# Two buffers in place of one for the carried conv and pool state of a decoder trunk's sample group

**Profile.** How to read it: one execution, slowest core, us unless ns; L and a number is a source line. 1 busy time by engine, 2 the same in 40 slices (tenths; PEclk the granted TensorE clock), 3 DMA queues, 4 the chain that set the end, 5 groups by cost and what they waited for, 6 DMA issues and landing times.

```text
span 14689.2 us, 125225 instructions; the slowest of 8 cores (14546.1 to 14689.2 us)
## 1 busy us (share of the span) xinstructions
PE 9712.8 (66%) x45188; PEld 4685.9 (32%) x45188; DVE 4555.7 (31%) x8316; ACT 1473.0 (10%) x3067; POOL 1518.7 (10%) x1444
## 2 busy tenths in 40 slices
PE   5887677588888477766657667655764554657555
PEld 2333233233333233333323333323332222333322
DVE  1123666411212111266531112111246665111121
ACT  2111000200000111100120000011110002000000
POOL 0111000011111011110101111101110000111100
PEclk9998888798999788887878888878887776888877
DMA  6999777499999699998869999969996775999999
GB/s 101 121 111 106 92 92 92 59 114 114 121 117 114 102 124 130 124 108 100 105 79 126 121 118 126 122 123 124 132 113 83 93 98 64 118 113 126 110 105 145
DMA packets 2719296, 1610.10 MB, mean 110 GB/s; under 512 B 236704, under 2 KB 2706976, under 8 KB 2716064
## 3 DMA queue, kind: packets, MB, share of 16 engines
q0 software_dynamic: 2480640, 1510.04, 87.1%
q1 hardware_dynamic: 238048, 92.06, 3.3%
HBM read 3081.59 MB, written 39.78 MB: 212 GB/s over the span
## 4 chain that ended last, share of the span: by engine, by line
DMA 42%; PE 30%; DVE 17%; issue 5%; ACT 4%; DVEq 1%; ACTq 0%; SPq 0%; POOLq 0%
DMA sb_wb<-w_in_o 18%; PE ps L304 15%; DMA sb_wb<-w_in_e 13%; DVE sb_RG L567 11%; PE ps L317 11%; DMA sb_RG<-stpT 4%; DMA sb_wb<-w_out_o 3%; DVE sb_RG L592 2%; PE ps L440 2%; DMA sb_wb<-w_out_e 2%; PE ps L349 1%; ACT sb_ug L327 1%; DMA sb_RG<-stcT 1%; PE ps L732 1%; DVEq L61 1%
## 5 line engine op out<-in xcount | busy, mean ns | idle before, releaser
L304 PE MATMUL ps<-sb_hT,sb_wb 128*128 128x384 bf16 (+1 forms) x27648 | 5737.1, 373 | 2417.9 <-DMA sb_wb<-w_in_o 1209.7
L304 PEld LDWEIGHTS ps<-sb_hT,sb_wb 128*128 128x128 bf16 x27648 | 2855.0, 105 | 5289.9 <-issue 3394.8
L317 PE MATMUL ps<-sb_wb,sb_yT 128*128 128x512 bf16 x10240 | 2337.9, 391 | 512.2 <-DVE sb_yT L639 209.1
L567 DVE SCALAR_TENSOR_TENSOR sb_RG<-sb_RG,sb_cols 128x512 f32<-128x512 f32 (+2 forms) x2880 | 1779.8, 618 | 310.1 <-DVE sb_RG L567 12.8
L317 PEld LDWEIGHTS ps<-sb_wb,sb_yT 128*128 128x128 bf16 x10240 | 1014.4, 100 | 1839.3 <-issue 731.0
L322 DVE TENSOR_TENSOR sb_xres<-ps,sb_xres 128x512 f32<-128x512 f32 x1280 | 885.6, 692 | 1683.1 <-PE ps L317 1683.1
L289 POOL DMA_DIRECT2D sb_wb<-w_in_e x576 | 633.1, 1099 | 5255.7 <-PE ps L304 3197.0
L741 DVE SCALAR_TENSOR_TENSOR sb_yT<-ps,sb_cols,sb_RG 128x384 bf16<-128x384 f32 (+1 forms) x192 | 127.1, 662 | 2640.0 <-ACT sb_RG L738 2619.9
L732 PE MATMUL ps<-sb_RG,sb_wb 128*128 128x384 bf16 (+1 forms) x3072 | 600.3, 356 | 322.3 <-DVE sb_RG L719 254.2
L289 POOL DMA_DIRECT2D sb_wb<-w_in_o x384 | 439.0, 1143 | 3528.1 <-PE ps L304 3090.7
L440 PE MATMUL ps<-sb_wb,sb_hT 128*128 128x512 bf16 x2560 | 609.5, 401 | 127.7 <-DMA sb_wb<-w_in_e 119.1
(11 more groups left out here) (102 smaller groups left out, 3072.9 us busy)
## 6 DMA issues: line engine op xcount, KB each, us to landing
sb_wb<-w_in_e POOLq DMA_DIRECT2D x576, 1024.0 KB, 16.8
sb_wb<-w_in_o POOLq DMA_DIRECT2D x384, 1024.0 KB, 18.7
sb_wb<-w_out_e POOLq DMA_DIRECT2D x192, 1024.0 KB, 11.9
sb_wb<-w_out_o POOLq DMA_DIRECT2D x192, 1024.0 KB, 12.4
sb_wb<-pool_w POOLq DMA_DIRECT2D x96, 1024.0 KB, 19.3
sb_xres<-xin SPq DMA_DIRECT2D x10, 2048.0 KB, 22.4
y<-sb_xres SPq DMA_DIRECT2D x9, 2048.0 KB, 10.6
sb_RG<-stcT SPq DMA_DIRECT2D x32, 240.0 KB, 6.2
```

The source lines that it names most:

```text
L304: tr.op("pe", lambda e: e.matmul(out, lhsT=lhsT, rhs=rhs, start=st, stop=last), reads=[("wb", s), "hT"], writes=[("ps", bk[fi])], sig=(las ...
L317: tr.op("pe", lambda e: e.matmul(out, lhsT=lhsT, rhs=rhs, start=(kc == 0), stop=(kc == 7)), reads=[("wb", s), "yT"], writes=[("ps", bk[i]) ...
L567: tr.op("dve", lambda e: e.scalar_tensor_tensor(out=cacc[:, 0:Tp], in0=ext[:, k:k + Tp], scalar=wk, in1=cacc[:, 0:Tp], op0=ALU.mult, op1=A ...
```

**Old kernel.**

| what | value |
|---|---|
| time, median of 2 runs | 14930.06 us (14895.84 to 14964.27) |
| profiled execution: time / span | 14690.21 us / 14689.2 us |
| TensorE busy (matmul) | 9712.8 us, 66% |
| VectorE / ScalarE busy | 4555.7 us, 31% / 1473.0 us, 10% |
| share of the chain that ended last: DMA / TensorE / VectorE | 42% / 30% / 17% |
| of it the pool state loads / the conv state loads | 4% / 1% |
| pool state loads: count, landing min/median/max | 64, 3.2/5.9/23.0 us |
| conv state loads: count, landing min/median/max | 32, 3.5/6.2/26.5 us |
| VectorE's wait for conv state (L578) | 24.8 us, 6 times |

**Task.**

```python
h = rmsnorm(x, g_in);  z = h @ w_in                       # both layers
# layer 0, branch B (conv); branch A is a chunked spatial gate
glu = glu_a * sigmoid(glu_b)
ext = concat([conv_prefix, glu], axis=1)                 # 30 past rows per sequence
c   = causal_dwconv(ext, conv_w, conv_b)                 # 31 taps, per channel
c   = layernorm_per_head(c);  y_b = silu(c) * silu(gate_b)
x   = x + concat([y_a, y_b]) @ w_out
# layer 1 (pooling mixer)
ext = concat([pool_prefix, xc], axis=1)                  # 15 past rows per sequence
d   = windowed_mean(ext, w in (2, 4, 8, 16)) - xc        # one window per channel group
y_c = (d @ pool_w[group]) * pool_scale * silu(gate_c)
x   = x + y_c @ w_out;  outputs: final rmsnorm(x), new states
```

**Modification.** The state buffers `cvs` and `xcs` become two each, picked by `fi`. The name of each is split in two: `P` for the state that the transfer writes, `N` for the new rows that VectorE or ScalarE writes. Readers of both parts name both, while the writer of the new rows names `N` alone. The transfers of each `fi` have a semaphore of their own. The instructions, the bytes and the order of issue on each engine are the same.

```diff
--- before.py
+++ after.py
@@ -261,7 +261,7 @@
         sgbb = [rg(TMAX) for _ in range(2)]
         sigb = rg(TMAX)
         cnb = [rg(TMAX) for _ in range(2)]
-        cvs = rg(NQ * (NPRE + DS))
+        cvs = [rg(NQ * (NPRE + DS)) for _ in range(2)]
         off[0] = 0
         dT_off = rg(CGT * TMAX // 2)
         LX = PPRE + TMAX
@@ -269,15 +269,16 @@
         sgcb = [rg(TMAX) for _ in range(2)]
         t16 = rg(16)
         LSX = NQ * (PPRE + DS)
-        xcs, sAs, sBs = rg(LSX), rg(LSX), rg(LSX)
+        xcs = [rg(LSX) for _ in range(2)]
+        sAs, sBs = rg(LSX), rg(LSX)
         dT = RG[:, dT_off:dT_off + CGT * TMAX // 2].bitcast(BF16)
 
         def fm(a, n):
             return RG[:, a:a + n]
 
         P3K = [("cb", q) for q in range(HT)] + [("cn", 0), ("cn", 1), ("sgb", 0), ("sgb", 1), "sig", "cvb", "sq",
-                                               "mean", "msq", "lnrstd", "cvs"]
-        P5K = ["dT", "xcb", "sA", "sB", ("sgc", 0), ("sgc", 1), "t16", "xcs", "sAs", "sBs"]
+                                               "mean", "msq", "lnrstd", ("cvsP", 0), ("cvsP", 1), ("cvsN", 0), ("cvsN", 1)]
+        P5K = ["dT", "xcb", "sA", "sB", ("sgc", 0), ("sgc", 1), "t16", ("xcsP", 0), ("xcsP", 1), ("xcsN", 0), ("xcsN", 1), "sAs", "sBs"]
 
         wb_i = [0]
 
@@ -569,29 +570,29 @@
                                           reads=["cvb", "cols", ("cb", q)], writes=[("cb", q)])
                             if has_s:
                                 LS = NPRE + DS
-                                ext3 = RG[:, cvs:cvs + NQ * LS].rearrange("p (q l) -> p q l", q=NQ)
+                                ext3 = RG[:, cvs[fi]:cvs[fi] + NQ * LS].rearrange("p (q l) -> p q l", q=NQ)
                                 tr.dma("sp", lambda e: e.dma_start(
                                     out=ext3[:, :, 0:NPRE], in_=stcT_d[j * 128:(j + 1) * 128, :].rearrange("p (q l) -> p q l", q=NQ)),
-                                    "stc", writes=["cvs"])
+                                    f"stc{fi}", writes=[("cvsP", fi)])
                                 pa3 = ps[ba[fi]][:, Tp:T].rearrange("p (q l) -> p q l", q=NQ)
                                 sg3 = sgt[:, Tp:T].rearrange("p (q l) -> p q l", q=NQ)
                                 tr.op("dve", lambda e: e.tensor_tensor(out=ext3[:, :, NPRE:LS], in0=pa3, in1=sg3, op=ALU.mult),
-                                      reads=[("ps", ba[fi]), "sig"], writes=["cvs"])
+                                      reads=[("ps", ba[fi]), "sig"], writes=[("cvsN", fi)])
                                 gq = fm(cnb[fi], 128)
                                 gq3 = gq.rearrange("p (q l) -> p q l", q=NQ)
                                 tr.op("act", lambda e: e.activation(out=gq3, in_=ext3[:, :, NPRE:LS], func=AF.Copy),
-                                      reads=["cvs"], writes=[("cn", fi)])
+                                      reads=[("cvsN", fi)], writes=[("cn", fi)])
                                 tr.dma("sp", lambda e: e.dma_start(out=gluTs_d[j * 128:(j + 1) * 128, :], in_=gq),
                                        f"glo{fi}", reads=[("cn", fi)])
                                 c3 = cacc[:, Tp:T].rearrange("p (q l) -> p q l", q=NQ)
                                 tr.op("dve", lambda e: e.tensor_scalar(out=c3, in0=ext3[:, :, 0:DS], scalar1=wk0, scalar2=cbias,
                                                                        op0=ALU.mult, op1=ALU.add),
-                                      reads=["cvs", "cols", ("cb", q)], writes=[("cb", q)])
+                                      reads=[("cvsP", fi), ("cvsN", fi), "cols", ("cb", q)], writes=[("cb", q)])
                                 for k in range(1, CONV_W):
                                     wk = cols[:, C_CW + j * CONV_W + k: C_CW + j * CONV_W + k + 1]
                                     tr.op("dve", lambda e: e.scalar_tensor_tensor(out=c3, in0=ext3[:, :, k:k + DS], scalar=wk, in1=c3,
                                                                                   op0=ALU.mult, op1=ALU.add),
-                                          reads=["cvs", "cols", ("cb", q)], writes=[("cb", q)])
+                                          reads=[("cvsP", fi), ("cvsN", fi), "cols", ("cb", q)], writes=[("cb", q)])
                     sgb_of = {}
                     bgbs = []
                     for pr in range(HT // 2):
@@ -691,19 +692,19 @@
                                       reads=["t16", "xcb"], writes=["dT"])
                         if has_s:
                             LS = PPRE + DS
-                            ext3 = RG[:, xcs:xcs + NQ * LS].rearrange("p (q l) -> p q l", q=NQ)
+                            ext3 = RG[:, xcs[fi]:xcs[fi] + NQ * LS].rearrange("p (q l) -> p q l", q=NQ)
                             tr.dma("sp", lambda e: e.dma_start(
                                 out=ext3[:, :, 0:PPRE], in_=stpT_d[cj * 128:(cj + 1) * 128, :].rearrange("p (q l) -> p q l", q=NQ)),
-                                "stp0", writes=["xcs"])
+                                f"stp{fi}", writes=[("xcsP", fi)])
                             px3 = ps[bx[fi]][:, Tp:T].rearrange("p (q l) -> p q l", q=NQ)
                             tr.op("act", lambda e: e.activation(out=ext3[:, :, PPRE:LS], in_=px3, func=AF.Copy),
-                                  reads=[("ps", bx[fi])], writes=["xcs"])
+                                  reads=[("ps", bx[fi])], writes=[("xcsN", fi)])
                             xo = fm(sgcb[fi], 128)
                             tr.op("act", lambda e: e.activation(out=xo, in_=ps[bx[fi]][:, Tp:T], func=AF.Copy),
                                   reads=[("ps", bx[fi])], writes=[("sgc", fi)])
                             tr.dma("sp", lambda e: e.dma_start(out=xcTs_d[cj * 128:(cj + 1) * 128, :], in_=xo),
                                    f"xco{fi}", reads=[("sgc", fi)])
-                            cur, curk = ext3, "xcs"
+                            cur, curk = ext3, [("xcsP", fi), ("xcsN", fi)]
                             for m in range(nstep):
                                 sh = 1 << m
                                 vs_ = (1 << (m + 1)) - 1
@@ -712,13 +713,13 @@
                                 nk = "sAs" if m % 2 == 0 else "sBs"
                                 c_, n_ = cur, nxt
                                 tr.op("dve", lambda e: e.tensor_tensor(out=n_[:, :, vs_:LS], in0=c_[:, :, vs_:LS], in1=c_[:, :, vs_ - sh:LS - sh], op=ALU.add),
-                                      reads=[curk], writes=[nk])
-                                cur, curk = nxt, nk
+                                      reads=curk, writes=[nk])
+                                cur, curk = nxt, [nk]
                             dsl3 = dT[:, jl * TMAX + Tp: jl * TMAX + T].rearrange("p (q l) -> p q l", q=NQ)
                             c_ = cur
                             tr.op("dve", lambda e: e.scalar_tensor_tensor(out=dsl3, in0=c_[:, :, PPRE:LS], scalar=1.0 / w, in1=ext3[:, :, PPRE:LS],
                                                                           op0=ALU.mult, op1=ALU.subtract),
-                                  reads=[curk, "xcs"], writes=["dT"])
+                                  reads=curk + [("xcsP", fi), ("xcsN", fi)], writes=["dT"])
                 for half in range(CGT // 8):
                     for pr in range(4):
                         dj0 = half * 8 + 2 * pr
```

**Estimate beforehand.** Weight traffic was taken to bound the rest, with bytes unchanged. About 100 us from pooling and 15 us from conv came off 14930 us, giving about 14815 us, range 14660 to 14935 us.

**Effect.** The kernel now needs 1.2% less time.

| what | before | after |
|---|---|---|
| time, median | 14959.18 us (22 runs) | 14777.65 us (23 runs) |
| ratio of the times | | 0.9875, 95% interval 0.9819 to 0.9931 |
| profiled execution, span of its slowest core | 14689.2 us | 14625.2 us |
| ahead of the first conv state load, mean of 8 cores | 10635.2 us | 10647.8 us |
| from that load to the first pool state load (the last block's conv stage) | 1586.5 us | 1570.2 us |

The account below looks back on a forecast made before the run.

Parts of the forecast that it names:

- The change acts on the last block's conv and pooling stages, and weight traffic bounds the rest: Only the last of three token blocks holds sample rows; its conv and pooling stages change, everything else keeps its instructions.
- A tail of about 12 us per group remains: Pooling stage, group ends: of TensorE's 254.2 us idle before the pooling matmuls, about 50 us would remain.
- PSUM lets TensorE run up to four pairs ahead, so that ScalarE's waits are not seen: Pooling stage: ScalarE's 661.8 us wait for state loads does not reach the end; TensorE's 254.2 us idle shows.
- The three weight blocks fetched in each idle time must still be paid, 104 us: Pooling stage: weights fetched during TensorE's idle time, about 26 us per group at 121 GB/s, 104 us, still cost time.
- The sum for the pooling stage, 100 us: Pooling stage: 254 us idle, less 50 us tail, less 104 us weights, leaves a gain of about 100 us.
- A second route by the DMA rows: Pooling stage: DMA share 0.98 over 2277.00 us against 1.06 without sample rows, some 172 us, roughly 77 the norm's: near 95.
- The conv stage gains 15 us: Last block's conv stage: VectorE waits only 24.8 us for state, since prompt taps cover the loads; gain 15 us.
- Small packets ahead of the weights make it slower: Earlier state loads delay weight loads about 1 us for each of 96, no tail recovered: about 15030 us; slower 0.02.
- The 115 us that were forecast: Whole kernel: the gains of the pooling and conv stages together, from 14930 us to about 14815 us.

**Why the prediction was right, and which of its terms were not.**

The main cause is that two pool state loads are in flight in the last block instead of one. Before, a load, ScalarE's copy, VectorE's sums and the next load formed a ring over 64 channel tiles. These come in four groups of 16, and the pooling matmuls of a group need all its tiles. At the four group ends TensorE waited 258.1 us for the last pooled tile (mean of the cores), and within the groups 88.0 us for a PSUM bank that ScalarE, waiting for a load, had not emptied. After the change these waits are 102.8 and 2.5 us, and the stretch from the first of these loads to the end is 2258.2 us instead of 2386.5 us. With 63 of the 64 loads left out of the kernel before, they are 20.4 and 3.9 us with everything else in place, which shows that the loads, not the sample tile's other work, made them; and since the change moves the same bytes, it was their order and not their bytes.

Neither half of the mechanism does it alone. With two names but one buffer the next load waits for VectorE's last read, and the wait for the last tile was 279.6 us. With two buffers under one name each, the next load stood in SyncE's queue behind a store that waited for ScalarE, which waited for the load before: 230.1 us, and a time of 0.9982 of the kernel before (0.9881 to 1.0083). Both rings must be open.

Point by point, by the steps of the prediction:

- *The change acts on the last block's conv and pooling stages, and weight traffic bounds the rest.* Right. What runs ahead of both took 10635.2 and 10647.8 us, and the wait for weights grew as the other waits fell: the idle time of TensorE went partly from one cause to the next.
- *A tail of about 12 us per group remains.* Too small. 102.8 us remained over four groups, about 26 us each. The engine that waits for the loads is now VectorE, 422.9 us in 55 waits on the slowest core. A load now lands in 17.6 us in the median, and it also goes out late, behind a slow instruction in SyncE's queue (last section); which of the two holds the tail was not tested. This took some 50 us from the gain.
- *PSUM lets TensorE run up to four pairs ahead, so that ScalarE's waits are not seen.* This step failed. They were seen: 88.0 us of waits for a bank in the trace of before, which the sum left out, and 2.5 us after. Leaving them out was a larger error than the tail, 85.5 us against some 50 us, and of the other sign.
- *The three weight blocks fetched in each idle time must still be paid, 104 us.* About right: TensorE's wait for the input weights grew from 363.6 to 453.8 us, by 90 us.
- *The sum for the pooling stage, 100 us.* From the measured waits: 155.3 us of tail and 85.5 us of PSUM less, 90.2 us of weights more, leaves about 151 us; all waits together fell by 142.4 us and the stretch by 128.3 us. The two errors cancelled in part, so that the sum came this close was in part luck.
- *A second route by the DMA rows: a share of 0.98 instead of 1.06 is worth 172 us, 77 of it in the norm ahead of the stage, so again near 95 us.* The norm did stay as it was, 147 us with a DMA share of 0.43 before (core 2) and 0.40 after (core 7). But at 1.06 that is worth 87 us, not 77. And 1.06 was not the limit of the stage: behind the norm the share went from 1.02 over 2130 us to 1.10 over 2033 us. That this route met the sum is no support for it.
- *The conv stage gains 15 us.* About right, as far as the traces show. The stage took 1570.2 us instead of 1586.5 us, and 1567.8 to 1576.1 us in all four traces with two conv buffers against 1586.5 and 1594.9 us in two traces of the kernel before; VectorE's wait for conv state is gone. The time is too coarse for an effect of 0.1%: with the conv half alone it was 0.9991 of the kernel before (0.992 to 1.0062).
- *Small packets ahead of the weights make it slower.* This did not happen on balance: the DMA share of the stage rose from 0.98 to 1.05 and the stretch became shorter.

The time measured, 0.9875 with an interval of 0.9819 to 0.9931, is a gain of 103 to 271 us on 14959.18 us. The 128 us seen in the pooling stretch and the 16 us in the conv stage lie within it together; what separates them from the middle of the interval, 187 us, no trace shows, and nothing is claimed for it. The 115 us that were forecast lie at its low end.

The Trainium skill, in "Trainium Kernel Development and Optimization", section "Best Practices", asks to double-buffer so that transfers overlap with compute. Here the rule alone showed no gain: with two buffers and one name each, the time was 0.9982 of the kernel before, with an interval that holds 1, and TensorE's wait at the group ends was still 230.1 us of 258.1 us; the measurement decides. The same page of the Trainium skill, section "Key Constraints", says that transfers issued from SyncE, ScalarE and GpSimd run on the same 16 DMA engines and interleave. The traces agree: a state load of SyncE took 20.40 us while GpSimd's weight loads streamed and 4.51 us when they paused.

**What to carry to other kernels.**

Here a second buffer gave overlap only once no other ring stayed closed: follow one load to the next through every engine and through the order of the issuing queue, and count the transfers in flight. Add up what the bounding engine waits for in the stage by all its releasers, since a wait behind an intermediate engine (here 88.0 us for PSUM banks) belongs to the same cause as the plain one. What is won is then reduced by the next bound, here the weights, which took back 90 us.

**What was not expected.**

Issuing a transfer became slow. The store of the new rows, on SyncE, before and after (count; issue time in ns, min/median/max):

```profile
L704 SPq DMA_DIRECT2D xcTs<-sb_RG x64: 332/340/341, 12490.3 to 14274.9; - x64
```

```profile
L705 SPq DMA_DIRECT2D xcTs<-sb_RG x64: 340/7176/17302, 12523.7 to 14209.9; - x64
```

The instruction took 0.34 us before and 7.2 us in the median after, on the same queue and with the same size. SyncE's queue in the first group after:

```profile
12608.32 9.22 SPq L705 DMA_DIRECT2D xcTs<-sb_RG  x1
12618.06 0.68 SPq L696 DMA_DIRECT2D sb_RG<-stpT  x1
12620.36 7.80 SPq L705 DMA_DIRECT2D xcTs<-sb_RG  x1
12628.31 1.67 SPq L696 DMA_DIRECT2D sb_RG<-stpT  x1
```

A state load goes out about every 10 us, each behind a store whose issue takes 7.8 to 9.2 us. What the slow issues share is a state load ahead of them in the queue that has not landed. With two names and one buffer, where a store follows the load of its own tile while that is in flight, the median was 3.8 us on core 7 and the longest issue 33.6 us. With two buffers under one name each, where a store always follows a landed load, it was 0.34 us on core 6, as before the change. On all eight cores of these traces every store that was issued with no state load in flight, among them 33 of the 512 after the change, took 0.33 to 0.35 us, and in the kernel with two names and one buffer all 480 that stood behind a load in flight took at least 1.09 us. So the queue of the issuing engine becomes part of the ring once stores stand behind loads in flight. In the chain that ended last, these issues take 54.9% of the stretch from 12590 to 12680 us after the change (core 7), and the state loads 34.5%. That the issues hold the remaining tail of 26 us per group is likely by these rows, but it was not tested, for instance by issuing both loads of a pair ahead of its stores.
